# Reading the dot products' second operand from PSUM, and two gate writes per gather, in a product-key expert layer

## Chip, cores and metric

The kernel runs on one core of one Trainium2 chip. The metric is device time in microseconds of one execution of the whole layer; less is better.

## What is computed

The reference is one decoder layer on 512 tokens of width 2048: attention and state-space heads with a first residual norm, then a channel layer that the change touches. The latter is cut here to what matters.

```python
q = (t @ w_qp).reshape(T, 8, 2, 128)
s = einsum('thic,ikc->thik', q, sub_keys)
...                                   # top 16 of 128 x 128 product keys, per token and head
gates = softmax(best_s)
u, v = expert_u[experts], expert_v[experts]      # 128 experts per token, rows of 2048
act = gelu(einsum('td,thkd->thk', t, u))
y = einsum('thk,thkd->td', gates * act, v)
x = layernorm(alpha * x + (1 + gt2) * y)
```

There are 16384 experts, two tables of 128 MB each.

## The kernel before, in words

The 512 tokens are four tiles of 128. The channel layer treats them in two ways, at the same time.

**Tiles 0 and 1: gathered rows.** For each of the 128 slots of a tile, GpSimd issues an indirect DMA that fetches one expert row of 8 KB for each of the 128 tokens, 1 MB in all (`gather`, L1405). VectorE forms the dot product with the token activations (`dot`, L1590). All this is one list of 514 rows: rows 0 to 127 and 128 to 255 are the dots of tiles 0 and 1 with `expert_u`; rows 256 to 383 and 385 to 512 fetch `expert_v`, and VectorE adds them up with their weights (`weighted_row`, L1604 and L1607); rows 384 and 513 fetch the residual and close a tile's sum (`close_sum`). Six buffers hold rows in flight. A gather into a buffer waits until VectorE is done with the row before in it (`row_used`). VectorE goes through the rows in order. Early ones lie between the selections of experts (`choose_head`), in an order written out by hand at the end of the kernel; from row 160 on they follow one another.

**Tiles 2 and 3: all experts, dense.** TensorE first multiplies all 16384 experts with the 256 tokens: 128 tiles of `expert_ut` of 1 MB stream in through three buffers on SyncE's queue, and each gives one 128x256 result in one PSUM bank (L1298). The eight banks are used in turn, and ScalarE applies GELU and writes the result into a piece (L1373); a piece holds eight tiles, 16 pieces in all. Four pieces stay in SBUF, twelve are stored to `hmat` and come back later. After that all results are weighted with a dense gate matrix: GpSimd writes the gates of tiles 2 and 3 into `gmat` in HBM with 256 indirect DMAs of 128 single words (`scatter`, L1412), reads them back by pieces of 1 MB (`load_gates`, L1419), VectorE multiplies a piece with them (`weigh_piece`, L1638), and TensorE multiplies the weighted piece with eight tiles of `expert_v` (L1309), 1024 matmuls of 512 columns that add up in all eight PSUM banks. The profile counts two records for each such float32 matmul.

**What sets the order.** GpSimd's queue is one list in program order: the gathers, with the scatters put between them from row SCATTER = 121 on, at four scatters for three gathers. At row GATE_LOAD = 316 it waits until all scatters have landed and loads the first two gate pieces; after that, piece q + 2 is loaded seven rows after piece q was weighted. On VectorE piece q is weighted right after row MULT_AT[q] = 328 + 12 q. TensorE's second dense part waits for piece q (`m_ok`) before its eight tiles. ScalarE's queue holds between the GELUs the exponentials of the gates (L1332), which wait for VectorE. At the end VectorE closes the dense sums (`dense_sums`, `dense_norm`), for which TensorE must be done.

PSUM banks 0 to 3 take the transposes of the activations before the dense part (L1263), which ScalarE copies out (L1326, counted in `ev_ok`).

Of the kernel before, what the change touches and what calls it, by code (L numbers as in the profile page):

```python
# [10 lines left out]
ALU = mybir.AluOpType  # L11
ACT = mybir.ActivationFunctionType
AX = mybir.AxisListType.X

P = 128
# [69 lines left out]
def hybrid_layer(nc, consts, x, c, positions, w_ada, b_ada, w_in, lam_re, lam_im, log_dt, ssm_b_re, ssm_b_im,  # L85
# [10 lines left out]
    with ctx:  # L96
# [1000 lines left out]
        for r in range(ITEMS):  # L1097
# [4 lines left out]
            uses.append(buffer.count(b))  # L1102
            held[b] = r

        SCATTER, SCATTERS = 121, 2 * SLOTS
        GATE_LOAD = 316
        MULT_AT = tuple(328 + 12 * q for q in range(PIECES))

        def picked_by(t, h):

# [2 lines left out]
        with ExitStack() as six:  # L1113
# [60 lines left out]
            with nc.Block() as block:  # L1174
# [50 lines left out]
                def _(pe):  # L1225
# [65 lines left out]
                    pe.wait_ge(q_ok, 32)  # L1291
                    for a in range(NK):
                        pe.wait_ge(tile_in[a % NSTREAM], 16 * (a // NSTREAM + 1))
                        if a >= 8:
                            pe.wait_ge(s_ok, a - 7)
                        w = stream[a % NSTREAM].rearrange("p (k e) -> p k e", k=KD)
                        for k in range(KD):
                            mm = pe.matmul(ps[:, a % 8, 0:DT], w[:, k, :], h2T_rest[:, k, P:3 * P],  # L1298
                                           start=(k == 0), stop=(k == KD - 1))
                        mm.then_inc(s_ps, 1)  # L1300
                    pe.wait_ge(s_ok, NK)
                    for z in range(NK):
                        i = NK + z
                        q, j = divmod(z, LEN)
                        if j == 0:
                            pe.wait_ge(m_ok, q + 1)
                        pe.wait_ge(tile_in[i % NSTREAM], 16 * (i // NSTREAM + 1))
                        for n in range(8):
                            mm = pe.matmul(ps[:, n, :], piece[q % KEEP][:, j, P * (n // 4):P * (n // 4 + 1)],  # L1309
                                           stream[i % NSTREAM][:, 512 * (n % 4):512 * (n % 4 + 1)],  # L1310
                                           start=(z == 0), stop=True, skip_group_check=True)
                        mm.then_inc(v_used, 1)

                @block.scalar
                def _(act):
                    def roots(n, ts):
                        act.wait_ge(ask, n + 1)
                        act.activation(rstd[:, ts], rstd[:, ts], ACT.Sqrt).then_inc(root, 1)

                    def h2_columns(t):  # L1320

                        for b in range(4):
                            act.wait_ge(tr_ok, 4 * t + b + 1)
                            for k in range(4 * b, 4 * b + 4):
                                dst = h2T_first[:, k, :] if t == 0 else h2T_rest[:, k, P * (t - 1):P * t]
                                ins = act.activation(dst, ps[:, b, P * (k % 4):P * (k % 4 + 1)], ACT.Identity,  # L1326
                                                     bias=modT[:, 48 + k:49 + k], scale=modT[:, 64 + k:65 + k])
                            ins.then_inc(ev_ok, 1)

                    def gate_exponentials(n, ts, hs):  # L1330
                        act.wait_ge(gate_a, n + 1)
                        act.activation(bests[:, ts, hs, :], bests[:, ts, hs, :], ACT.Exp).then_inc(gate_e, 1)  # L1332

                    def queries(grp):
                        tiles = GROUPS[grp]
                        width = P * len(tiles)
                        for m in range(2 * PH + 1):
                            n = 16 * grp + m
                            if m < 2 * PH:
                                act.wait_ge(q_ps, n + 1)  # L1340
                                if n >= 2:
                                    act.wait_ge(k_ps, n - 1)
                                act.copy(qm[:, m % 2, 0:width], ps[:, 4 + m % 2, 0:width]).then_inc(q_ok, 1)
                            if m == 1:
                                act.wait_ge(x1_st, 16 * (tiles[-1] + 1))
                            if m >= 1:
                                act.wait_ge(k_ps, n)
                                act.copy(scores[:, tiles[0]:tiles[-1] + 1, m - 1, :],  # L1348
                                         ps[:, 6 + (m - 1) % 2, 0:width].rearrange("p (t k) -> p t k", k=NK)).then_inc(k_ok, 1)

                    def gelu(t):
                        act.wait_ge(hid_ok, t + 1)
                        act.activation(hiddens[t], hiddens[t], ACT.Gelu).then_inc(act_ok, 1)

                    roots(0, slice(0, 1))
                    roots(1, slice(0, 1))
                    h2_columns(0)
                    queries(0)
                    gate_exponentials(0, slice(0, 1), slice(0, PH))
                    for n, t in enumerate((1, 2, 1, 3, 2)):  # L1360
                        roots(2 + n, slice(t, t + 1))
                    h2_columns(1)
                    roots(7, slice(3, 4))
                    h2_columns(2)
                    h2_columns(3)
                    queries(1)
                    act.wait_ge(panel_used, first["end"])
                    for a in range(NK):
                        p, j = divmod(a, LEN)
                        act.wait_ge(s_ps, a + 1)  # L1370
                        if j == 0 and p >= KEEP:
                            act.wait_ge(piece_st[p % KEEP], 16 * (p // KEEP))
                        act.activation(piece[p % KEEP][:, j, :], ps[:, a % 8, 0:DT], ACT.Gelu).then_inc(s_ok, 1)  # L1373
                        if a == 2:
                            gate_exponentials(1, slice(1, 2), slice(0, PH))
                        if a in (20, 32, 44, 56):
                            n = (20, 32, 44, 56).index(a)
                            gate_exponentials(2 + n, slice(0, 2), slice(2 * n, 2 * n + 2))
                        if a == 64:
                            gelu(0)  # L1380
                    gelu(1)
                    for n, t in enumerate((0, 1, 2, 3)):
                        roots(8 + n, slice(t, t + 1))

                @block.gpsimd
                def _(pool):
# [34 lines left out]
                    lots = [(t, s) for h in range(PH) for t in (2, 3) for s in range(TOPK * h, TOPK * (h + 1))]  # L1421
                    sent = 0
                    for r in range(ITEMS):
                        while sent < SCATTERS and r >= SCATTER + (3 * sent) // 4:
                            if sent == 0:
                                pool.wait_ge(gates_zeroed, 16 * 16)
                            if sent % 64 == 0:
                                pool.wait_ge(gate_ok, sent // 64 + 1)
                            scatter(*lots[sent])
                            sent += 1  # L1430
                        if r == GATE_LOAD:
                            pool.wait_ge(tr_ok, 4 * 3)
                            for n in range(2):
                                pool.wait_ge(scattered[n], 16 * SLOTS)
                            load_gates(0)
                            load_gates(1)
                        for q, at in enumerate(MULT_AT[:-2]):
                            if r == at + 7:
                                load_gates(q + 2)
                        if r == STORE0:  # L1440
                            pool.wait_ge(out_ok, 1)
                            pool.dma_start(out_v[:, 0, :], gather_buf[buffer[X_AT[0]]]).then_inc(out_st, 16)
                        if before[r] == X_AT[0]:
                            pool.wait_ge(out_st, 16)
                        gather(r)
# [8 lines left out]
                def _(dve):  # L1454
# [126 lines left out]
                    def coefficients(t):  # L1581

                        dve.wait_ge(act_ok, t + 1)
                        v(dve.tensor_tensor(coef, hiddens[t], gates[:, t, :], ALU.mult))

                    def dot(r):
                        t, s = divmod(r, SLOTS)
                        b = buffer[r]
                        dve.wait_ge(row_in[b], 16 * uses[r])
                        dve.tensor_tensor_reduce(gather_buf[b], gather_buf[b], h2[t], 1.0, 0.0, ALU.mult, ALU.add,  # L1590
                                                 hiddens[t][:, s:s + 1]).then_inc(row_used, 1)
                        if s == SLOTS - 1:
                            dve.wait_ge(row_used, r + 1)
# [126 lines left out]
                    modulate(1)  # L1720
                    rows(2)

                    for h in range(PH):
                        choose_head(1, h)
                        rows(5)
# [58 lines left out]
```

## Time and profile before

| | us |
|---|---|
| Median of three runs | 3943.5 (3941.22 to 3943.89) |
| The profiled execution | 3930.78 |
| Its span | 3929.0 |
| TensorE busy | 3277.6 |
| VectorE busy | 2438.6 |
| GpSimd busy | 1615.8 |
| Bytes moved by DMA | 1108.41 MB, mean 282 GB/s |

The span runs from the first to the last instruction of the profiled execution; its own time is 1.8 us longer. All times below are counted from the start of the span. "Share" is the mean busy share of the 16 DMA engines. PE stands for TensorE, DVE for VectorE, ACT for ScalarE, POOL for GpSimd and SP for SyncE.

### The profile page before, as it was taken

Reading aid. Unit: us, or ns where it says so; the run is one execution under the profiler, and the core shown is the slowest. Engines: PE = TensorE matmul, PEld = TensorE weight load, DVE = VectorE, ACT = ScalarE, POOL = GpSimd, SP = SyncE. Lnnn points to the kernel's source line nnn. Section 1 sums busy time; section 2 is a strip of 40 time slices with the busy share of each in tenths; the row PEclk is TensorE's granted clock in tenths of the full one; section 3 lists DMA queues with packets and bytes.
Section 4 is the critical chain, followed back from the end, with each engine's and each line's share of the span. In section 5 each row is a group of like instructions: output and inputs, shape, how many; then the busy total and the mean of one; then the engine's idle time right before and its main releaser. Section 6 shows DMA issues by size and latency. Waiting matters only on the chain.

```text
span 3929.0 us, 30229 instructions
## 1 busy us (share of the span) xinstructions
PE 3277.6 (83%) x11390; PEld 2131.2 (54%) x11390; DVE 2438.6 (62%) x3686; ACT 368.7 (9%) x817; POOL 1615.8 (41%) x1003
## 2 busy tenths in 40 slices
PE   3898988899987896899999999991004999999996
PEld 3743333486645785558888888880001444444442
DVE  6438999827723388688988544444447556555564
ACT  0112222112220100101000000000000000000000
POOL 0005666401000022234478888888886223222220
PEclk9899999995578998899999999995556999999998
DMA  9642221349536876688999999997669999999993
GB/s 284 196 129 64 86 77 53 106 148 323 161 130 212 291 247 256 245 328 355 410 386 397 377 377 377 379 355 235 202 209 398 417 417 419 417 417 418 418 419 150
DMA packets 377936, 1108.41 MB, mean 282 GB/s; under 512 B 62864, under 2 KB 264128, under 8 KB 272448
## 3 DMA queue, kind: packets, MB, share of 16 engines
q0 software_dynamic: 119872, 574.80, 38.7%
q1 hardware_dynamic: 257920, 531.68, 37.5%
q8 instruction: 91, 1.49, 0.1%
q14 instruction: 53, 0.43, 0.0%
HBM read 1068.48 MB, written 37.93 MB: 282 GB/s over the span
## 4 chain that ended last, share of the span: by engine, by line
PE 56%; issue 9%; DVE 2%; DMA 1%; ACT 0%; DVEq 0%; PEldq 0%
PE ps L1298 23%; PE ps L1309 22%; PE ps L1249 6%; PE ps L1276 6%; DMA wring<-in_w_qp 1%; DVE small L1473 1%; DMA wring<-in_expert_v 1%; PE ps L1233 0%; ACT area L1326 0%; DVE resid L1491 0%; DVE resid L1492 0%; DVE resid L1484 0%; DVE area L1484 0%; DVE region_b L1590 0%; DVE wring L1655 0%
## 5 line engine op out<-in xcount | busy, mean ns | idle before, releaser
L1298 PE MATMUL ps<-area,wring 128*128 128x256 f32 x4096 | 884.3, 379 | 0.6 <-ACT resid L1348 0.6
L1298 PEld LDWEIGHTS ps<-area,wring 128*128 128x128 f32 x4096 | 778.2, 190 | 106.5 <-ACT resid L1348 0.8
L1309 PE MATMUL ps<-wring 128*128 128x512 f32 x1024 | 444.4, 596 | 351.3 <-issue 342.8
L1405 POOL DMA_INDIRECT region_b<-in_expert_u,picks x211 | 350.8, 1663 | 776.0 <-DVE hidden L1590 372.6
L1590 DVE CUSTOM_DVE_ANT_0 region_b<-region_b,area 128x2048 f32<-128x2048 f32 x211 | 478.4, 2291 | 248.7 <-DMA region_b<-in_expert_u,picks 246.5
L1607 DVE SCALAR_TENSOR_TENSOR area<-region_b,small,area 128x2048 f32<-128x2048 f32 x167 | 392.4, 2351 | 300.7 <-DMA region_b<-in_expert_v,picks 299.6
L1412 POOL DMA_INDIRECT gmat<-small,picks x256 | 520.5, 2033 | 78.1 <-issue 78.1
L1309 PEld LDWEIGHTS ps<-wring 128*128 128x128 f32 x1024 | 195.9, 192 | 599.0 <-issue 589.6
L1309 PE MATMUL ps<-wring,area 128*128 128x512 f32 x1024 | 440.1, 592 | 0.0
L1405 POOL DMA_INDIRECT region_b<-in_expert_v,picks x169 | 236.6, 1400 | 382.3 <-DVE area L1607 355.6
L1309 PEld LDWEIGHTS ps<-wring,area 128*128 128x128 f32 x1024 | 194.6, 190 | 244.9 <-issue 244.7
L221 DVE SCALAR_TENSOR_TENSOR ada_acc<-wring,small,ada_acc 128x256 f32<-128x256 f32 x588 | 269.3, 524 | 0.0
L1276 PE MATMUL ps<-area,wring 128*128 128x128 f32 (+1 forms) x1024 | 236.7, 393 | 16.5 <-DMA wring<-in_w_qp 10.1
L566 PE MATMUL ps<-area,wring 128*128 128x512 f32 x512 | 236.7, 616 | 5.9 <-DVE resid L743 5.2
L1249 PE MATMUL ps<-wring,area 128*128 128x256 f32 x1024 | 227.8, 384 | 14.8 <-PEq L977 10.6
L1249 PEld LDWEIGHTS ps<-wring,area 128*128 128x128 f32 x1024 | 195.4, 192 | 47.5 <-issue 21.0
L1276 PEld LDWEIGHTS ps<-area,wring 128*128 128x128 f32 x1024 | 161.9, 201 | 83.3 <-DMA wring<-in_w_qp 10.6
L566 PEld LDWEIGHTS ps<-area,wring 128*128 128x128 f32 x512 | 98.6, 198 | 156.5 <-issue 156.5
L672 POOL TENSOR_TENSOR region_b<-region_b 128x512 f32<-128x512 f32 x32 | 48.0, 1500 | 306.0 <-DVE region_b L720 306.0
L1607 DVE SCALAR_TENSOR_TENSOR area<-wring,small,area 128x2048 f32<-128x2048 f32 x42 | 98.7, 2350 | 111.8 <-DMA wring<-in_expert_v,picks 111.3
L1607 DVE SCALAR_TENSOR_TENSOR area<-resid,small,area 128x2048 f32<-128x2048 f32 x43 | 101.1, 2351 | 104.1 <-DMA resid<-in_expert_v,picks 103.8
L218 DVE TENSOR_SCALAR ada_acc<-wring,small 128x256 f32<-128x256 f32 x84 | 29.1, 388 | 202.0 <-DMA wring<-in_w_ada 201.8
(276 smaller groups left out, 3372.2 us busy)
## 6 DMA issues: line engine op xcount, KB each, us to landing
wring<-in_expert_ut SPq DMA_DIRECT2D x128, 1024.0 KB, 8.5
wring<-in_expert_v SPq DMA_DIRECT2D x128, 1024.0 KB, 9.1
wring<-in_w_ada SPq DMA_DIRECT2D x48, 2048.0 KB, 9.4
wring<-in_w_in SPq DMA_DIRECT2D x16, 2048.0 KB, 9.7
wring<-in_w_out SPq DMA_DIRECT2D x16, 2048.0 KB, 8.9
wring<-in_w_qp SPq DMA_DIRECT2D x16, 2048.0 KB, 9.8
gmat<-zero POOLq DMA_DIRECT2D x16, 1024.0 KB, 16.3
resid<-in_x SPq DMA_DIRECT2D x8, 1024.0 KB, 12.5
```

The costliest lines, as they stand in the source:

```text
L221: ins = dve.scalar_tensor_tensor(ada_acc[:, k % 2, :], w[:, k, :], csig[:, k:k + 1], ada_acc[:, k % 2, :], ALU.mult, ALU.add)
L566: mm = pe.matmul(ps[:, 5 + m % 2, :], w[:, k, P * (m % 2):P * (m % 2) + P], hT[:, k, :], start=(k == 0), stop=(k == KD - 1))
L672: pool.tensor_tensor(w[4], w[4], w[5], ALU.add).then_inc(summed, 1)
L1249: mm = pe.matmul(ps[:, 4 + n % 4, 0:PC], lhs, w[:, k, :], start=(k == 0), stop=(k == KD - 1))
L1276: mm = pe.matmul(ps[:, 4 + m % 2, 0:width], w[:, k, P * (m % 2):P * (m % 2) + P], hT2[:, k, :], start=(k == 0), stop=(k == KD - 1))
L1298: mm = pe.matmul(ps[:, a % 8, 0:DT], w[:, k, :], h2T_rest[:, k, P:3 * P], start=(k == 0), stop=(k == KD - 1))
L1309: mm = pe.matmul(ps[:, n, :], piece[q % KEEP][:, j, P * (n // 4):P * (n // 4 + 1)], stream[i % NSTREAM][:, 512 * (n % 4):512 * (n % 4 + 1) ...
L1405: pool.indirect_dma_start(gather_buf[b], None, table, bass.IndirectOffsetOnAxis(ap=index, axis=0))\
L1412: pool.indirect_dma_start(gmat, bass.IndirectOffsetOnAxis(ap=picks[:, t, s:s + 1], axis=0), gates[:, t, s:s + 1], None, compute_op=ALU.add ...
L1473: ins = dve.bn_stats(stats[:, q, :], src[:, 512 * q:512 * (q + 1)])
L1590: dve.tensor_tensor_reduce(gather_buf[b], gather_buf[b], h2[t], 1.0, 0.0, ALU.mult, ALU.add, hiddens[t][:, s:s + 1]).then_inc(row_used, 1)
L1607: ins = dve.scalar_tensor_tensor(a, gather_buf[b], coef[:, s:s + 1], a, ALU.mult, ALU.add)
```

## The change

Four things are changed. The dots of rows 40 to 255 take the token activations from PSUM banks 0 to 3, where VectorE copies them once per tile (`turn_to`), rather than from SBUF. The first dense part of TensorE rotates over banks 4 to 7 alone, so it may run three tiles ahead of GELU and not seven, and the second part waits until row 255 is done (`hid_ok`). GpSimd issues two scatters per gather. The first gates are loaded at row 252, and piece q is weighted at row 262 + 14 q.

```diff
+        FROM_PSUM = 40
+        h2_psum = ps[:, 0:4, :].rearrange("p a b -> p (a b)")
         SCATTER, SCATTERS = 121, 2 * SLOTS
-        GATE_LOAD = 316
-        MULT_AT = tuple(328 + 12 * q for q in range(PIECES))
+        GATE_LOAD = 252
+        MULT_AT = tuple(262 + 14 * q for q in range(PIECES))
...
-                        if a >= 8:
-                            pe.wait_ge(s_ok, a - 7)
+                        if a >= 4:
+                            pe.wait_ge(s_ok, a - 3)
...
-                            mm = pe.matmul(ps[:, a % 8, 0:DT], w[:, k, :], h2T_rest[:, k, P:3 * P],
+                            mm = pe.matmul(ps[:, 4 + a % 4, 0:DT], w[:, k, :], h2T_rest[:, k, P:3 * P],
...
                     pe.wait_ge(s_ok, NK)
+                    pe.wait_ge(hid_ok, 2)
...
-                        act.activation(piece[p % KEEP][:, j, :], ps[:, a % 8, 0:DT], ACT.Gelu).then_inc(s_ok, 1)
+                        act.activation(piece[p % KEEP][:, j, :], ps[:, 4 + a % 4, 0:DT], ACT.Gelu).then_inc(s_ok, 1)
...
-                        while sent < SCATTERS and r >= SCATTER + (3 * sent) // 4:
+                        while sent < SCATTERS and r >= SCATTER + sent // 2:
...
+                    def turn_to(t):
+
+                        v(dve.tensor_copy(h2_psum, h2[t]))
+
                     def dot(r):
...
+                        if r == SLOTS:
+                            turn_to(1)
                         dve.wait_ge(row_in[b], 16 * uses[r])
-                        dve.tensor_tensor_reduce(gather_buf[b], gather_buf[b], h2[t], 1.0, 0.0, ALU.mult, ALU.add,
+                        dve.tensor_tensor_reduce(gather_buf[b], gather_buf[b], h2[t] if r < FROM_PSUM else h2_psum, 1.0, 0.0, ALU.mult, ALU.add,
...
+                    assert done[0] == FROM_PSUM
+                    dve.wait_ge(ev_ok, 4 * TT)
+                    turn_to(0)
                     for h in range(PH):
                         choose_head(1, h)
```

## Rows read from the trace of the kernel before

**Rows 1.** Windows by stage: start:end, length, busy us and instructions by engine, clock, DMA.

```profile
core 0: us, PE busy (x) PEld busy (x) DVE busy (x) ACT busy (x) POOL busy (x), PEclk, DMA share, GB/s
1980.40:2662.00 681.60, 681.60 (x3159) 599.78 (x3157) 387.88 (x571) 46.30 (x108) 584.87 (x318) 1.00 1.03 377
2662.00:2955.50 293.50, 0.11 (x1) 0.00 (x0) 134.48 (x60) 1.98 (x3) 252.97 (x135) 0.50 0.68 212
3002.60:3841.60 839.00, 828.16 (x1920) 366.32 (x1921) 482.33 (x217) 0.20 (x1) 221.64 (x196) 0.99 1.01 416
```

**Rows 2.** TensorE's timeline: start, us, instruction, count, idle time before; repeating stretches left out.

```profile
1777.79 884.32 PE L1298 MATMUL ps<-area,wring 128*128 128x256 f32 x4096 [0.57 <-ACT resid L1348]
3004.94 43.68 PE L1309 MATMUL ps<-wring 128*128 128x512 f32 x96 [342.83 <-issue]
...
3786.83 110.03 PE L1309 MATMUL ps<-wring,area 128*128 128x512 f32 x256
```

**Rows 3.** GpSimd's timeline from the last scatter, and VectorE's first weighting of a piece.

```profile
2943.55 1.60 POOL L1412 DMA_INDIRECT gmat<-small,picks  x1 [0.30 <-issue]
...
2955.45 0.98 POOL L1419 DMA_DIRECT2D area<-gmat  x1
...
3002.56 2.28 DVE L1638 TENSOR_TENSOR wring<-wring,area 128x2048 f32<-128x2048 f32 x1
```

**Rows 4.** Windows of the gathers, L1405, alone: busy us and count on GpSimd.

```profile
1980.40:2955.50 975.10, 317.28 (x195) 0.85 0.92 327
2662.00:2955.50 293.50, 103.51 (x60) 0.50 0.68 212
```

**Rows 5.** Windows of the scatters, L1412, alone.

```profile
1980.00:2955.50 975.50, 520.51 (x256) 0.85 0.92 327
1980.40:2662.00 681.60, 371.10 (x182) 1.00 1.03 377
2662.00:2955.50 293.50, 149.41 (x74) 0.50 0.68 212
```

**Rows 6.** GpSimd's timeline beside a selection of experts and the dots after it.

```profile
2014.35 1.00 POOL L1405 DMA_INDIRECT region_b<-in_expert_u,picks  x1 [0.30 <-issue]
2015.65 1.58 POOL L1412 DMA_INDIRECT gmat<-small,picks  x1 [0.30 <-issue]
...
2020.99 2.37 POOL L1405 DMA_INDIRECT region_b<-in_expert_u,picks  x1 [0.30 <-issue]
2023.66 2.49 POOL L1412 DMA_INDIRECT gmat<-small,picks  x1 [0.30 <-issue]
```

**Rows 7.** VectorE's timeline at the same time.

```profile
2020.20 2.29 DVE L1590 CUSTOM_DVE_ANT_0 wring<-wring,area 128x2048 f32<-128x2048 f32 x1
2022.41 2.29 DVE L1590 CUSTOM_DVE_ANT_0 region_b<-region_b,area 128x2048 f32<-128x2048 f32 x1
```

**Rows 8.** Both timelines in an earlier stretch: GpSimd's elementwise work beside VectorE's.

```profile
317.82 1.27 POOL L677 TENSOR_TENSOR region_b<-region_b 128x512 f32<-128x512 f32 x1
319.04 1.71 POOL L678 TENSOR_TENSOR region_b<-region_b 128x512 f32<-128x512 f32 x1
...
316.43 2.47 DVE L720 TENSOR_TENSOR region_b<-region_b,ps 128x512 f32<-128x512 f32 x4
318.82 0.81 DVE L690 SCALAR_TENSOR_TENSOR region_b<-kc,small,region_b 128x512 f32<-128x512 f32 x1
```

**Rows 9.** Groups of the whole span on VectorE: a two-input and a one-input operation.

```profile
L1645 DVE TENSOR_TENSOR wring<-ps,resid 128x2048 f32<-128x2048 f32 x2 | 4.6, 2292 | 43.6 <-PE ps L1309 43.5
L1484 DVE TENSOR_SCALAR area<-resid,small 128x2048 f32<-128x2048 f32 x4 | 5.4, 1346 | 0.1
```

**Rows 10.** Timelines: VectorE after row 39, ScalarE at the last exponentials of the gates.

```profile
1630.44 0.49 DVE L1522 MAX8 top<-resid 128x8 f32<-128x128 f32 x2 [30.01 <-ACT resid L1348]
...
2171.78 0.38 ACT L1373 ACTIVATE area<-ps 128x256 f32<-128x256 f32 x1 [6.52 <-PE ps L1298]
...
2180.54 0.26 ACT L1332 ACTIVATE bests<-bests 128x64 f32<-128x64 f32 x1 [7.08 <-DVEq L1566]
```

**Rows 11.** VectorE's timeline at the end: row 513, the last gathered tile, the dense sums.

```profile
3841.59 2.29 DVE L1619 SCALAR_TENSOR_TENSOR region_b<-region_b,area 128x2048 f32<-128x2048 f32 x1
...
3851.11 2.29 DVE L1629 TENSOR_TENSOR region_b<-region_b,resid 128x2048 f32<-128x2048 f32 x1
...
3896.90 2.29 DVE L1645 TENSOR_TENSOR wring<-ps,resid 128x2048 f32<-128x2048 f32 x1 [43.50 <-PE ps L1309]
```

## Prediction

> **What bounds the kernel now.** I read the windows by stage first, because shares over the whole span mix stages with different limits. From 1980 to 2662 TensorE is busy all the time, from 2662 to 2955 it does nothing, and from 3003 on it is busy again [rows 1]. TensorE's timeline gives the hole its size: the first dense part ends at 1777.8 + 884.3 = 2662.1, the second starts at 3004.9, 342.8 later [rows 2]. Next I asked what ends the hole. Its releaser is given as "issue", so the rows of the other engines have to tell it: the last scatter is issued at 2943.6, GpSimd starts to load the gates at 2955.5 (12 us later, the scatters have to land), and VectorE weights the first piece at 3002.6, 47 us after that [rows 3]. The matmuls follow 2.4 us later. So the hole is GpSimd's queue: in 975 us it holds 256 scatters and 195 gathers, 5.0 us per gather, and 838 us of busy time with 0.3 us behind each of the 451 instructions fill that stretch [rows 4, 5].
>
> After the hole a third view matters. In the 839 us from the first weighting to row 513 the DMA engines are full, at a share of 1.01 and 416 GB/s, and TensorE is busy as well [rows 1]. One MB costs 1.0486 / 0.416 = 2.52 us there. What moved is 185 gathered rows, 119 tiles of `expert_v` (128 less three in SBUF at the start and six still to come), 14 gate pieces, 12 pieces from `hmat` and three vectors, 333 transfers of 1 MB: 333 x 2.52 = 839 us. That the sum meets the window says that this stretch is DMA work and nothing else. Both ends lie close together: VectorE is done with the gathered tiles at 3853.4 and then waits 43.5 us for TensorE, and 32.1 us of closing work follow (3896.9 to 3929.0) [rows 11].
>
> **What GpSimd's instructions cost.** A gather that starts during the selection of experts takes 1.00 us and a scatter 1.58; the same instructions that start inside a dot product take 2.37 and 2.49 [rows 6]. The gather of 2020.99 ends at 2023.36 and the first dot ends at 2022.49 [rows 7]: GpSimd waits until VectorE's instruction is over, and then does its own 0.9 to 1 us. Does an operand in PSUM take this wait away? No gather of this trace shows it well, but an earlier stretch does. GpSimd's 128x512 elementwise operation takes 1.27 us beside VectorE's L720, which has one input in PSUM, and 1.71 us beside L690, which has both in SBUF [rows 8]. I take from it that a dot with an input in PSUM holds GpSimd up no more.
>
> The Trainium skill, "SBUF — State Buffer", section "Who interferes with whom", says that VectorE with at most one SBUF input, outside its two-port modes, does not contend with GpSimd; the 1.27 us agree. The same section supposes that a `tensor_tensor` with both inputs in SBUF takes only the read side of the shared ports, while the generation of descriptors needs the write side. By that a dot would never have delayed a gather's descriptors, and there would be nothing to win; the rows of the gathers speak against it.
>
> **The change part by part.** *The queue up to the gate load.* From row 121 to row 252 it now holds 131 gathers and the same 256 scatters. If no dot holds it up: 131 x (1.00 + 0.30) + 256 x (1.57 + 0.30) = 170 + 479 = 649 us. If all are held up as before, with the means of the whole stretch, 317.3 / 195 = 1.63 and 520.5 / 256 = 2.03 [rows 4, 5]: 131 x 1.93 + 256 x 2.33 = 253 + 597 = 850 us.
>
> *The DMA engines during it.* Twice as many scatters per row come in while TensorE's stream runs. What does a scatter cost there? In the hole the share is 0.68 over 293.5 us, which is 200 us; 60 gathers at 2.55 make 153, so 74 scatters cost 47 us, 0.63 each [rows 1, 4, 5]. In the stretch before, the share is 1.03 but only 377 GB/s are moved; if the 9.4% missing to 416 are the scatters', it is 64 us for 182, 0.35 each, and that is the upper end there, because more does not fit into the 681.6 us [rows 1, 5]. The stream and the stores to `hmat` take 140 MB in 884 us, 166 GB/s, 0.40 of the capacity. So 128 gathers and 256 scatters need (128 x 2.52 + 256 x 0.35) / 0.60 = (322 + 90) / 0.60 = 687 us. The lower end is the queue's own 649, and as the share says full I take 680. At 0.63 it is (322 + 161) / 0.60, but after 2662 the stream's share is free: 409 of the 483 us are done by 2662, and the other 74 end at 2736, that is 756 us.
>
> *The first weighting.* 1980 + 680 + 12 + 47 = 2719 instead of 3002.6. The 12 and 47 us are those of before; ten rows instead of twelve lie between, worth 5 us that I leave out. The hole shrinks from 342.8 to about 59 us.
>
> *The rest is DMA work.* At that point 251 rows are left and not 185, with all 125 tiles still to come, so 251 + 125 + 14 + 12 + 3 = 405 transfers, 405 x 2.52 = 1021 us, and row 513 is reached at 3740. Is TensorE done by then? Sixteen tiles take 110.0 us [rows 2], so a piece 54.9. Between two weightings lie 14 rows, eight tiles, a gate piece and three quarters of a stored one, 23.75 x 2.52 = 59.9 us; TensorE waits 5 us per piece and is done after 15 x 59.9 + 54.9 = 953 us, at 3672, 68 us before the rows. So the gathered rows set the end now. (Before: 21.75 x 2.52 = 54.8, which is TensorE's own pace.) Behind row 513 come the 11.8 us to the end of its tile and the 32.1 us of the dense sums, which no longer overlap anything: 44 us. After TensorE is done the rows run at about 2.6 us rather than 2.52, 3 us more. Span: 2719 + 1021 + 44 + 3 = 3787 us.
>
> *A check by bytes.* From 1980 to the end the same data has to move. The hole ran at a share of 0.68; filling it up to 1.01 over 293.5 us gives 96 us, and the stretch in which the dense sums waited gives back at most 43.5 us. Together 140, and 3929 - 140 = 3789.
>
> *Small edits.* `turn_to` has no row of its own; the bounds are 1.35 us (one input, SBUF to SBUF) and 2.29 us [rows 9]. The first copy and its wait for `ev_ok` fall into the 30 us in which VectorE waits after row 39 [rows 10], the second into its waits for rows. I take 2.3 us, hidden; without that cover it would be 4.6. The dot itself keeps its time: L1645 with an input in PSUM takes 2292 ns, the dots 2.29 us [rows 7, 9]. Four banks instead of eight: ScalarE waits 7.1 us for VectorE at tile 56 and frees a bank at 2182 instead of 2172 [rows 10]; TensorE may now be three tiles ahead, 3 x 6.9 = 21 us, so the 10 us are covered. If the rows up to there are 5% later, 10 us more, about nothing is left of it and TensorE may lose some us, but it has 57 us to spare (2719 less 2662). The wait for row 255 costs nothing, since piece 0 comes after row 262.
>
> **The rivals.** *A little more.* If scatters cost less than 0.35 us, the queue's 649 us hold, and freed gathers between rows 40 and 121 may bring row 121 some 8 us forward (my guess, below the 1.4 us by which one gather shrinks in each of eight selections): first weighting at 1972 + 649 + 59 = 2680, span 3748. For it: GpSimd never waited for DMA in that stretch. Against: the share of 1.03.
>
> *A dear scatter.* At 0.63 us the first weighting is at 1980 + 756 + 59 = 2795, span 3863. For it: it is the price where DMA has room. Against: 182 such scatters would not fit into the full stretch before.
>
> *The hold stays.* If the dot's PSUM operand frees nothing (the wait comes from the write of the product into SBUF, say), two scatters per gather cost the full 850 us: first weighting at 1980 + 850 + 59 = 2889, row 513 at 3910, span 3957, slower than before. The point from which this decides is a first weighting later than 3929 - 1068 = 2861, for then the 66 rows moved behind it cost more than the earlier start gives. Against it stand 1.27 and 1.71 us. This is also where the supposition of the section "Who interferes with whom" would lead.
>
> **How the numbers follow.** The profiled execution took 3930.8 us, 1.8 over its span, and the median is 12.7 above that. So 3787 is 3789 for such an execution and some 3800 as a median. I give 0.70 to this, 0.12 to a little more (3762), 0.10 to the dear scatter (3878), 0.06 to the hold that stays (3972) and 0.02 to things unseen. The drain of 1021 us is known to about 1%, 10 us either way. The range from 3760 to 3860 takes in the first two cases, and leaves out most of the other two. A measurement can tell about 0.2% from no change. Faster 0.93, same 0.01, slower 0.06.
>
> **What would show it.** Scatters of 1.6 and gathers of 1.0 us throughout rows 121 to 252 show that the hold is gone; 2.5 us show the last rival. The gate load should be at about 2672, the first L1638 at 2719, and TensorE's hole 59 us. In the drain 416 GB/s, TensorE with a wait of about 5 us before each piece, done some 68 us before row 513; VectorE without a wait for TensorE at the end. I am wrong if the first dense part ends well after 2662, if the drain moves less than 410 GB/s, or if the wait for TensorE is still there at the end.

## The result, and the profile after

The changed kernel takes 3756.9 us as the median of four runs (3750.67 to 3759.53), the kernel before 3942.4 us (3933.76 to 3943.89). The ratio is 0.9532, with a 95% interval from 0.9513 to 0.955: 4.7% faster. The direction and its cause were forecast, but the time lies 3 us under the range of 3760 to 3860, and one term of the sum was 35 us too large. The profiled execution has a span of 3748.5 us, where the prediction's sum was 3787.

The windows by stage of the changed kernel, cut at its own events (first scatter, end of the first dense part, first weighting, row 513), answer to [rows 1] (the columns are those named there):

```profile
1963.10:2653.50 690.40, 690.26 (x3199) 608.92 (x3197) 391.10 (x574) 46.70 (x111) 543.46 (x397) 1.00 1.05 378
2653.50:2678.30 24.80, 0.00 (x0) 0.00 (x0) 16.80 (x10) 1.87 (x3) 12.44 (x8) 0.54 1.01 422
2678.30:3704.70 1026.40, 898.80 (x2048) 395.46 (x2048) 637.69 (x282) 0.20 (x1) 334.43 (x262) 0.94 1.01 415
3704.70:3748.50 43.80, 0.00 (x0) 0.00 (x0) 38.23 (x35) 0.61 (x3) 0.57 (x1) 0.50 0.17 72
```

The hole in TensorE's work has gone from 343 to 27.5 us. The third line is the drain, the stretch from the first weighting to row 513: the DMA engines are full for 1026 us at 415 GB/s, and all 2048 matmul records of the second dense part lie inside it, so TensorE is done before row 513. Its timeline shows the waits before some pieces:

```profile
1769.04 884.32 PE L1300 MATMUL ps<-area,wring 128*128 128x256 f32 x4096 [0.57 <-ACT resid L1351]
2680.87 44.03 PE L1312 MATMUL ps<-wring 128*128 128x512 f32 x96 [27.52 <-DVE wring L1647]
2733.25 70.92 PE L1312 MATMUL ps<-wring 128*128 128x512 f32 x160 [8.35 <-DMA wring<-in_expert_v]
...
2923.81 57.48 PE L1312 MATMUL ps<-wring 128*128 128x512 f32 x128 [6.80 <-DVE wring L1647]
...
3526.01 111.69 PE L1312 MATMUL ps<-wring,area 128*128 128x512 f32 x256 [4.15 <-DVE area L1647]
```

The last matmul ends at 3637.7. GpSimd's timeline beside three dots, and then from the last scatter to the gate load:

```profile
1987.37 0.99 POOL L1408 DMA_INDIRECT wring<-in_expert_u,picks  x1 [0.30 <-DVE hidden L1599]
...
2016.09 1.56 POOL L1415 DMA_INDIRECT gmat<-small,picks  x1 [0.30 <-issue]
...
2021.14 1.56 POOL L1415 DMA_INDIRECT gmat<-small,picks  x1 [0.30 <-issue]
...
2608.16 1.56 POOL L1415 DMA_INDIRECT gmat<-small,picks  x1 [0.30 <-issue]
...
2615.07 0.95 POOL L1422 DMA_DIRECT2D area<-gmat  x1 [0.30 <-issue]
```

VectorE's timeline beside them, with the second `turn_to` (the COPY), and the first weighting:

```profile
1987.19 2.28 DVE L1599 CUSTOM_DVE_ANT_0 region_b<-region_b,ps 128x2048 f32<-128x2048 f32 x1
...
2011.16 2.29 DVE L1591 COPY ps<-area 128x2048 f32<-128x2048 f32 x1
...
2014.66 2.29 DVE L1599 CUSTOM_DVE_ANT_0 region_b<-region_b,ps 128x2048 f32<-128x2048 f32 x1 [1.20 <-DMA region_b<-in_expert_u,picks]
2019.29 2.29 DVE L1599 CUSTOM_DVE_ANT_0 region_b<-region_b,ps 128x2048 f32<-128x2048 f32 x1 [2.33 <-DMA region_b<-in_expert_u,picks]
...
2678.33 2.28 DVE L1647 TENSOR_TENSOR wring<-wring,area 128x2048 f32<-128x2048 f32 x1
```

The gather of 1987.37 starts inside the dot of 1987.19 to 1989.47 and takes 0.99 us; the scatters of 2016.09 and 2021.14 start inside the dots of 2014.66 and 2019.29 and take 1.56. So it is throughout: of the instructions from the first scatter to the gate load 70 gathers and 102 scatters start inside a dot, and none of them takes more than 1.00 and 1.61 us. (Six others take up to 2.09 us; each starts inside one of the short two-input operations by which VectorE selects experts.) GpSimd's groups in that stretch, with the gathers into the most frequent target, are:

```profile
L1415 POOL DMA_INDIRECT gmat<-small,picks x256 | 403.5, 1576 | 78.1 <-issue 77.8 <-DVE hidden L1599 0.3
L1408 POOL DMA_INDIRECT region_b<-in_expert_u,picks x94 | 93.7, 996 | 28.6 <-issue 26.8 <-DVE hidden L1599 1.5 <-DMA gmat<-small,picks 0.3
```

where the means were 2033 ns and 1.63 us before [rows 4, 5]. The idle time in both lines is 0.3 us before each instruction and no more: the queue never stands still in this stretch.

### The profile page after: what moved, and what is told of

It reads as the page before. It is cut to its first block, busy times and chain, and to the rows that moved or that the text cites. A ratio compares the mean times of both kernels' runs of the same rounds, so it can differ in the third digit from the quotient of the medians.

```text
span 3748.5 us, 30238 instructions
## 1 busy us (share of the span) xinstructions
PE 3282.9 (88%) x11390; PEld 2132.4 (57%) x11390; DVE 2441.7 (65%) x3688; ACT 368.1 (10%) x817; POOL 1341.7 (36%) x1003
## 3 DMA queue, kind: packets, MB, share of 16 engines
q8 instruction: 91, 1.49, 0.2%
## 4 chain that ended last, share of the span: by engine, by line
DMA 28%; POOL 13%; PE 12%; DVE 10%; issue 4%; ACT 0%; DVEq 0%; PEldq 0%; POOLq 0%
DMA resid<-in_expert_v,picks 13%; DMA region_b<-in_expert_v,picks 11%; POOL gmat L1415 9%; PE ps L1251 6%; PE ps L1278 5%; DMA region_b<-in_expert_u,picks 3%; POOL region_b L1408 3%; DVE region_b L1599 3%; DVE area L1616 2%; DMA wring<-in_w_qp 1%; POOL wring L1408 1%; DVE small L1476 1%; POOL resid L1408 1%; PE ps L1235 0%; DMA resid<-in_expert_u,picks 0%
## 5 line engine op out<-in xcount | busy, mean ns | idle before, releaser
L1599 DVE CUSTOM_DVE_ANT_0 region_b<-region_b,ps 128x2048 f32<-128x2048 f32 x171 | 386.8, 2286 | 230.5 <-DMA region_b<-in_expert_u,picks 229.5
L1408 POOL DMA_INDIRECT region_b<-in_expert_u,picks x211 | 239.6, 1136 | 830.5 <-DVE hidden L1599 444.8
L1312 PE MATMUL ps<-wring 128*128 128x512 f32 x1024 | 452.9, 605 | 58.7 <-DVE wring L1647 50.2
L1415 POOL DMA_INDIRECT gmat<-small,picks x256 | 403.5, 1576 | 78.1 <-issue 77.8
L1408 POOL DMA_INDIRECT region_b<-in_expert_v,picks x169 | 221.3, 1309 | 485.7 <-DVE area L1616 426.9
```

The lines of the kernel that those rows point to most:

```text
L1408: pool.indirect_dma_start(gather_buf[b], None, table, bass.IndirectOffsetOnAxis(ap=index, axis=0))\
L1415: pool.indirect_dma_start(gmat, bass.IndirectOffsetOnAxis(ap=picks[:, t, s:s + 1], axis=0), gates[:, t, s:s + 1], None, compute_op=ALU.add ...
```

## The experiments

There are ten runs, in three groups: 1 to 4, 5 to 8, and 9 with 10. Each group ran on a chip of its own, together with the kernel before, and the ratios are to the kernel before on that chip.

**1. All dots from SBUF again.** What is the schedule worth without the freed queue?

```diff
-                        if r == SLOTS:
-                            turn_to(1)
...
-    ... gather_buf[b], h2[t] if r < FROM_PSUM else h2_psum, ...
+    ... gather_buf[b], h2[t], ...
...
-                    turn_to(0)
```

> The changed kernel with all dots from SBUF again and without the two copies; the two scatters per gather, the early gate load and the weighting every 14 rows stay. Theory (a dot with both inputs in SBUF holds GpSimd up): gathers and scatters of rows 121 to 252 go back to means near 1.6 and 2.0 us, the queue takes 131 x 1.93 + 256 x 2.33 = 850 us, the first weighting comes near 1963 + 850 + 63 = 2876, and the span is 2876 + 1026 + 44 = 3946 us. Rival (the schedule alone made the gain): 3750 us with means of 1.0 and 1.58 us.

The ratio to the kernel before is 0.9949 (0.9931 to 0.9967), the span 3914.9 us. GpSimd's groups from the first scatter to the gate load, and then a dot and the first weighting on VectorE's timeline, and a gather on GpSimd's:

```profile
L1415 POOL DMA_INDIRECT gmat<-small,picks x256 | 526.1, 2055 | 78.1 <-issue 78.1
L1408 POOL DMA_INDIRECT region_b<-in_expert_u,picks x94 | 123.5, 1313 | 28.7 <-issue 28.7
L1408 POOL DMA_INDIRECT wring<-in_expert_u,picks x24 | 38.1, 1589 | 16.8 <-DVE hidden L1597 9.8 <-issue 7.0
L1408 POOL DMA_INDIRECT resid<-in_expert_u,picks x14 | 21.9, 1565 | 4.3 <-issue 4.3
```

```profile
2768.04 2.29 DVE L1597 CUSTOM_DVE_ANT_0 region_b<-region_b,area 128x2048 f32<-128x2048 f32 x1 [2.71 <-DMA region_b<-in_expert_u,picks]
...
2844.41 2.29 DVE L1645 TENSOR_TENSOR wring<-wring,area 128x2048 f32<-128x2048 f32 x1
...
2768.94 2.26 POOL L1408 DMA_INDIRECT resid<-in_expert_u,picks  x1 [0.30 <-issue]
```

The hold is back, and the rival is refuted. How the hold works can be read from the ends. The dot of 2768.04 ends at 2770.33, and the gather of 2768.94 ends 0.87 us behind it. All 40 gathers of this stretch that start inside a dot end 0.86 to 0.88 us behind it, wherever inside it they start, and the scatters 1.43 to 1.49 us; only three scatters that start in a dot's first 0.04 us are not held.

The first weighting is 32 us earlier than reckoned. The gathers take (123.5 + 38.1 + 21.9) / 132 = 1.39 us, not 1.63, which is 31 us, and 44 us lie between gate load and weighting, not 63; the scatters' mean is 0.02 us higher, 5 us in all, and the first scatter comes 13 us later. The hold is paid per dot and not per instruction: 131 x 0.39 + 256 x 0.48 = 174 us over 131 dots, 1.3 us each; in the kernel before it was 195 x 0.63 + 256 x 0.46 = 241 us over 195 rows, 1.2 us each. The same 256 scatters beside fewer dots meet fewer holds. TensorE's timeline shows something else:

```profile
2227.88 465.19 PE L1300 MATMUL ps<-area,wring 128*128 128x256 f32 x2144 [33.28 <-ACT area L1376]
```

ScalarE waited 57 us for VectorE before the last exponentials of the gates, and with four banks this reached TensorE.

**2. The dots from PSUM, with the schedule of before.**

```diff
-        GATE_LOAD = 252
-        MULT_AT = tuple(262 + 14 * q for q in range(PIECES))
+        GATE_LOAD = 316
+        MULT_AT = tuple(328 + 12 * q for q in range(PIECES))
...
-                        while sent < SCATTERS and r >= SCATTER + sent // 2:
+                        while sent < SCATTERS and r >= SCATTER + (3 * sent) // 4:
```

> The changed kernel with the schedule of before: four scatters per three gathers, gates loaded at row 316, weighting at 328 + 12 q. Theory (GpSimd is freed, and then the DMA engines pace the rows of the first dense part at (2.52 + 0.3) / 0.60 = 4.7 us): row 267 at the end of that part, gate load near 2840, first weighting near 2880, TensorE done 890 us later, span near 3802 us, with TensorE setting the end. Rival (only the schedule matters): 3929 us.

Ratio 0.9703 (0.9668 to 0.9738), span 3811.2 us, TensorE's hole 229.8 us, first weighting at 2884.6. The theory holds to 9 us. The window from 1985 to 2640, inside the first dense part, is the row of most use in this study:

```profile
1985.00:2640.00 655.00, 655.00 (x3037) 576.60 (x3036) 419.09 (x559) 45.06 (x105) 485.98 (x353) 1.00 1.06 410
```

The DMA engines moved 410 GB/s there, beside 201 scatters; in the same window the changed kernel moved 376 GB/s beside 247. GpSimd's 486 us of work with 0.3 us behind each of 353 instructions leave 63 us of waiting: not the queue but the DMA engines paced this kernel.

**3. No scatters.** This kernel leaves out the gate writes, so the gates of tiles 2 and 3 are zero.

```diff
-                            scatter(*lots[sent])
...
-                            for n in range(2):
-                                pool.wait_ge(scattered[n], 16 * SLOTS)
```

> The changed kernel with the 256 scatters and the wait for them left out, so tiles 2 and 3 get gates of zero. The stretch of the first dense part moved 378 GB/s of 416; if this 9% of 690 us is what the scatters took, or kept free through the queue, the end comes 63 us earlier: span near 3686 us. If the scatters cost the DMA engines 0.35 us each, as the prediction had it, 90 us: 3659. If they cost nothing that matters, 3748.

Span 3685.8 us, 62.7 less than the changed kernel, as the first of the three forecasts had it (3686); 3659, for 0.35 us each, and 3748 are both ruled out. The span alone does not say whether the scatters' own work or the queue they fill cost the 63 us. The same window does:

```profile
1985.00:2640.00 655.00, 655.00 (x3036) 576.62 (x3035) 423.04 (x559) 45.05 (x105) 150.93 (x159) 1.00 1.01 419
```

419 GB/s is what the engines carry in this stretch. Against it experiment 2 lost (419 - 410) / 419 x 655 = 14 us to 201 scatters: 0.07 us each at most, a fifth of the 0.35 that the prediction charged. The share, 1.03 in the kernel before, 1.05 in the changed one and 1.06 in experiment 2, did not show which of them had room.

**4. Three scatters per gather.**

```diff
-                        while sent < SCATTERS and r >= SCATTER + sent // 2:
+                        while sent < SCATTERS and r >= SCATTER + sent // 3:
```

> The changed kernel with three scatters per gather instead of two. The bytes are the same. Theory (in rows 121 to 252 GpSimd's queue sets the pace, and the DMA engines have room there): 86 rows at 6.9 us end at 2556, the gathers behind them run at DMA pace, gate load near 2708, first weighting near 2758, span near 3828 us. Rival (the DMA engines are full throughout, so the order is of no account): 3750 us.

Ratio 0.9784 (0.9748 to 0.982), span 3843.7 us. The same bytes, 95 us later: the rival falls. The windows of the paced rows and of those behind them (the middle one leaves out the wait of TensorE that the first one holds):

```profile
2200.00:2560.00 360.00, 311.47 (x1432) 273.84 (x1433) 128.87 (x144) 19.85 (x51) 296.57 (x209) 0.93 0.93 295
2260.00:2550.00 290.00, 290.00 (x1346) 255.28 (x1345) 94.66 (x85) 16.33 (x43) 238.82 (x168) 1.00 0.99 323
2560.00:2650.00 90.00, 90.00 (x419) 79.23 (x418) 50.45 (x44) 4.99 (x13) 23.56 (x26) 1.00 1.01 418
```

323 GB/s while the queue paces and TensorE runs, 418 as soon as the scatters are over; and the share of the 323 is 0.99. TensorE also waited 53.7 us for ScalarE at 2195, as in experiment 1: ScalarE waits for VectorE before the last exponentials, and four banks let this reach TensorE. That wait keeps bytes back too, and may be why the span is 16 us over the forecast; no run parts the two.

**5. Eight scatters per five gathers.**

```diff
-        GATE_LOAD = 252
-        MULT_AT = tuple(262 + 14 * q for q in range(PIECES))
+        GATE_LOAD = 284
+        MULT_AT = tuple(294 + 13 * q for q in range(PIECES))
...
-                        while sent < SCATTERS and r >= SCATTER + sent // 2:
+                        while sent < SCATTERS and r >= SCATTER + (5 * sent) // 8:
```

> The changed kernel with eight scatters per five gathers (1.6 per row), gates loaded at row 284, weighting at 294 + 13 q. A row of the queue then costs 1.30 + 1.6 x 1.87 = 4.29 us, close to the 4.2 us at which the DMA engines deliver rows beside the stream. Theory (in the changed kernel the queue left the DMA engines 9% of room in the first dense part, and 0.35 us per scatter was too dear): 163 rows at 4.3 us, first weighting near 2727, row 513 after 373 transfers x 2.52 = 940 us at 3667, span near 3711 us, with the DMA engines at 410 GB/s or more all the way. Rival (the scatters cost the DMA engines 0.35 us each, so they were full already): the bytes are the same, span 3748 us or a little more.

Ratio 0.9501 (0.9474 to 0.9528), median 3739.1 us; the profile has a span of 3737.4 us. The first dense part moves more, the window is

```profile
1985.00:2640.00 655.00, 655.00 (x3036) 576.62 (x3035) 407.17 (x550) 45.05 (x105) 523.87 (x380) 1.00 1.06 402
```

but only 11 us of the 37 us come. (On this chip the kernel of experiment 6, which has the changed kernel's queue, took 3756.5 us, and three of the four executions here took 3736.9 to 3739.6.) The first weighting is at 2746.4, 19 us late, and row 513 at 3693.6. From row 256 on VectorE's `weighted_row` has both inputs in SBUF and holds GpSimd again; 28 rows of this kernel's queue lie behind that point (scatter mean 1.63 us over the stretch, gather 1.07, together some 27 us more than at 1.58 and 0.99).

**6. A piece every 12 rows** (`MULT_AT = 262 + 12 q`).

> The changed kernel with a piece weighted every 12 rows instead of 14. Theory (TensorE's waits before the pieces are covered, since the gathered rows set the end): TensorE's waits vanish, it is done some 60 us earlier, at about 3575, row 513 stays at 3705, span 3748 us within 5. Rival (these waits, 5 us per piece, are on the path): span 3690 us.

Median 3756.5 us, span 3751.8 us. TensorE waits for no weighting after the first and ends at 3577.1, 60 us earlier than in the changed kernel; row 513 is at 3708.0. The waits before the pieces were covered.

**7. The closing of tiles 2 and 3 moved forward**, with a piece every 12 rows. The square roots for the norms change their order with it, which the cut leaves out.

```diff
+                    rows(480 - done[0])
+                    dense_sums(0)
+                    rows(4)
+                    dense_sums(1)
+                    rows(4)
+                    dense_norm(0)
+                    rows(4)
+                    dense_norm(1)
                     rows(ITEMS - done[0])
                     close_norm(1)
...
-                    dense_sums(0)
-                    dense_sums(1)
-                    dense_norm(0)
-                    dense_norm(1)
```

> The changed kernel with weighting every 12 rows and the closing of tiles 2 and 3 (27 us of VectorE and two stores) moved from the end to rows 480 to 492. Theory (the last 44 us are bare since the rows set the end, but from TensorE's end on VectorE needs 2.48 us per row where DMA needs 2.52, so most of the 27 us is paid between rows): 3575 + 45 x 2.48 + 27 + 12 + 3 = 3729, a gain of about 20 us. Rival (VectorE has room there): the whole 32 us, 3716. If the end is not VectorE's but stays with the stores: 3748.

Median 3759.9 us, span 3758.5 us: nothing gained, where 20 us were forecast. Row 513 comes at 3733.3, 25 us later than in experiment 6, of which 3 us were there at the first weighting (2685.2 against 2682.3), so some 22 of the 27 us of work are paid between the rows; and the end now is the last store of the gathered tile, issued at 3745.4, whose 13 us I had put at 3:

```profile
3742.83 2.29 DVE L1638 TENSOR_TENSOR region_b<-region_b,resid 128x2048 f32<-128x2048 f32 x1
3745.41 0.57 POOL L1453 DMA_DIRECT2D out_x<-region_b  x1 [27.81 <-DVE region_b L1638]
```

**8. Four banks alone**, on the kernel before.

```diff
-                        if a >= 8:
-                            pe.wait_ge(s_ok, a - 7)
+                        if a >= 4:
+                            pe.wait_ge(s_ok, a - 3)
...
-    ... ps[:, a % 8, 0:DT] ...
+    ... ps[:, 4 + a % 4, 0:DT] ...
```

> The kernel before, with the first dense part on banks 4 to 7 alone and nothing else changed. Theory (GELU frees a bank within 0.4 us, and the 7 us that ScalarE waits for VectorE at tile 56 fit into the three tiles that TensorE may run ahead): no wait of TensorE, span 3929 us within 4. Rival (TensorE is held up at tile 60, since ScalarE's waits for the gates' exponentials now reach it): up to 10 us in the first dense part, of which nothing is seen at the end either, since the hole behind it takes them up.

The last two lines of the cut stand for the same edit in the matmul and in the GELU. Ratio 0.9994 (0.9978 to 1.001); TensorE has no wait in the first dense part.

**9 and 10. Seven scatters per four gathers, and the changed kernel beside it.**

```diff
-        GATE_LOAD = 252
-        MULT_AT = tuple(262 + 14 * q for q in range(PIECES))
+        GATE_LOAD = 271
+        MULT_AT = tuple(282 + 13 * q for q in range(PIECES))
...
-                        while sent < SCATTERS and r >= SCATTER + sent // 2:
+                        while sent < SCATTERS and r >= SCATTER + (4 * sent) // 7:
```

> The changed kernel with seven scatters per four gathers (1.75 per row), gates loaded at row 271, weighting at 282 + 13 q: between the changed kernel and the one with eight per five. A row of the queue costs 1.30 + 1.75 x 1.87 = 4.57 us, 150 rows 686 us, first weighting near 2715. If the end is set by the bytes not moved while the queue paces, it lies between those two, span near 3742 us, 0.1 to 0.4% under the changed kernel of the same chip. If eight per five gained by its later weighting, and not by its fuller DMA engines, no different from it, 3737. If TensorE's end (at 3640 against row 513) decides, 3750.

> The changed kernel itself, on the same chip as the one with seven scatters per four gathers, to compare the two: span 3748 us within 8, ratio to the kernel before 0.953.

Seven per four: ratio 0.9472 (0.9452 to 0.9493), median 3734.8 us (3729.21 to 3735.19 over five). The changed kernel on the same chip: 0.9527 (0.9506 to 0.9549), 3754.1 us (3753.05 to 3761.02), with a span of 3751.9 us, as expected. So seven per four beats the changed kernel by 0.5%. Against eight per five it is not shown to be faster: that ran on another chip, and the intervals of the ratios (0.9452 to 0.9493 and 0.9474 to 0.9528) overlap. Its windows row and its first weighting:

```profile
1985.00:2640.00 655.00, 655.00 (x3037) 576.60 (x3036) 393.35 (x544) 45.06 (x105) 536.28 (x389) 1.00 1.06 394
...
2706.67 2.29 DVE L1647 TENSOR_TENSOR wring<-wring,area 128x2048 f32<-128x2048 f32 x1
```

It moves less in the first dense part than eight per five (394 against 402 GB/s), but its last scatter (2644.0) and gate load (2653.6) come before TensorE's hole, and few scatters meet a weighted row (mean 1.59 us): the holds cost some 10 us, against 27. Row 513 is at 3683.2 in this profile, against 3704.7 and 3693.6. The expectation, a span near 3742 us between the two, was not met: the profile has 3727.1, and no execution is above 3733.0.

## Why the prediction came out as it did

**The bound and the mechanism** were as read: the hole was GpSimd's queue, and a dot with one input in PSUM does not hold it. Experiments 1 and 2 part the gain of 180.5 us of span: the schedule alone 14 (18 by the medians), the PSUM operand alone 118, both together 48 more than the sum. Both experiments keep the four banks, which alone changed nothing (experiment 8); in experiment 1 they let TensorE wait 33 us, so the 14 may be somewhat low. The excess comes with the gate load, at 2800 and 2837 us in the two and at 2615 with both changes: the two-per-gather queue reaches it early only when it is not held. The Trainium skill, "SBUF — State Buffer", section "Who interferes with whom", states that one SBUF input outside the two-port modes does not contend; 0.996 us per gather against 1.39 with both inputs in SBUF agree. Its supposition that a two-input operation does not reach the generation of descriptors does not fit these indirect DMAs, held 1.2 to 1.3 us per dot.

**The step that failed** is "the DMA engines during it", the term of 680 us. It read the 9.4% between 377 and 416 GB/s as the scatters' work, 0.35 us each, because the share said full. Experiments 2 and 3 give 0.07 us at most; the 9.4% was mostly room that a paced queue left, and experiment 4 shows the same order of work with still more room, 323 GB/s at a share of 0.99. With 0.07 us that sum gives (322 + 18) / 0.60 = 567 us, below the queue's own bound of 649 us, which I had set aside as the lower end and which was the value: first scatter to last 645 us. I also added 12 us for landing, though the queue's sum already holds the four gathers behind the last scatter: the gate load came 6.9 us after that scatter, 651.9 us after the first one and not 692.

**The other terms.** The first weighting came at 2678.3 and not 2719, 41 us earlier: 40 of this from the queue, 17 from a start at 1963 instead of 1980, less 16 since 63 us and not 47 lie between gate load and weighting, now that the stream still runs beside. That reason for the 16 us is argued, not shown. Of the 17 us 9 are from freed gathers: from the gather of row 40 to the first scatter 381.1 us pass, against 390.2 before and in experiment 1. The rest, 8 us, was there at row 40, and 5 of it at row 0, which no edit touches; that part is luck. The drain took 1026 us for 1021, the tail 43.8 for 47. TensorE was done 67 us before row 513, where 68 was forecast.

**The check by bytes** gave 3789 and so seemed to confirm 3787, but it rested on the same reading: it filled the hole and took the stretch before it as full.

**The range.** "A little more" was the right case, at 3748 and, as a median, 3762. That its first weighting of 2680 lies 2 us from the 2678.3 measured is partly luck: the start came 9 us before its 1972, and the rest took 715 us for 708. I set the low end at 3760, almost on the middle of that case, though the drain alone was known only to 10 us. Its chance of 0.12 was too small and its width was left out. That the median fell outside by 3 us hangs on a small thing besides: it lay 6.2 us above the profiled execution, where 12.7 had been added. The term of 680 us would have been wrong all the same.

The signs named for being wrong did not come, as none of them tested the term that failed: the first dense part ended at 2653, the drain moved 415 GB/s, and VectorE did not wait for TensorE at the end. The sign that told was the gate load, at 2615 instead of 2672.

**The small edits** cost what was said: the copy takes 2.29 us, the upper bound, and the dots keep 2.29 us. The Trainium skill, "VectorE: DVE Perf Modes", section "Why PSUM operands drop a tier", puts float32 with a PSUM operand at the slowest mode; 2290 ns against 1346 for a one-input operation within SBUF [rows 9] agree. Four banks are free only while the rows keep their pace: 0 us in experiment 8, 33 in 1, 54 in 4.

**The slower rival** was overpriced even where its cause is real: experiment 1, with the full hold, is not slower than before but 0.5% faster (0.9931 to 0.9967).

## What to carry to other kernels

When a queue and the DMA engines run side by side, the busy share does not say which of them paces; the bytes per second beside the waits of the queue do, and a kernel without the suspected load gives the true capacity in one run. Set the rate of cheap queue work so that the queue's time per row is near the DMA engines' time per row, and try the neighbours: 1.6 and 1.75 scatters per gather both beat 2, but 1.6, nearest by the sum, was not shown to be the best, as part of its queue ran into the weighted rows. Where a check of a sum uses the same reading as the sum, it checks nothing.

## What the runs showed of the hardware

Writes of 128 single words that add up in HBM cost the full DMA engines at most about 0.07 us each (410 against 419 GB/s with 201 of them in 655 us), though the share rises to 1.06 and each takes 1.58 us of GpSimd's queue. The share can read 0.99 while only 323 GB/s are moved (experiment 4). With both inputs in SBUF a dot of 2.29 us delays the gather or scatter that starts inside it until its end, and 0.87 us (gather) or 1.45 us (scatter) follow (experiment 1). The hold is paid once per dot, 1.2 to 1.3 us. With one input in PSUM no dot held anything: 70 gathers and 102 scatters of the changed kernel started inside one and took at most 1.00 and 1.61 us.
